# A diffusion block on eight cores: w_ada loads, row sums and probability buffers in another order

### Which function is being tuned?

```python
mod = silu(c) @ w_ada + b_ada                  # 6 vectors of 1,024 (shift, scale, gate, twice)
h = rms_norm(x) * (1 + sc1) + sh1              # the same for the context rows
p = h @ w_in                                   # 1,024 -> 2 x 512 conv, 3 x 512 q, k, v
conv = silu(layer_norm(depthwise_conv31(glu(p_conv))))
na = neighbourhood_attention(q, k, v, k_ctx, v_ctx, rpb)   # 8 heads of 64
x = x + gt1 * rms_norm(concat(conv, na) @ w_out)
h = rms_norm(x) * (1 + sc2) + sh2
s = (h @ w_q) . sub_keys                       # 8 heads, top 16 of 128 x 128 experts
x = x + gt2 * rms_norm(sum(g * gelu(h . u[idx]) * v[idx]))  # 128 rows of 8 KB per token
```

### What was edited?

The first two w_ada tiles are requested ahead of weight tile 6 and the next two sooner by two weight tiles. The sums 0, 1 and 2 run after taps 18, 21 and 24, the sums 3 to 6 between the steps of the layer norm, sum 7 after the first two heads' biased scores. Sums ahead of attention are eight and not nine, and one more tile is summed on VectorE (`ROW_SUMS` 14, was 13). The mean's matmul comes after the third q piece. The first turn of probabilities comes ahead of the last v piece. The turned probabilities have three buffers, and the row `g_post2` moves for that into the region of the output weights, so that it is loaded with `g_post1`.

```diff
+        g_post2 = wide.take(D)
+        PROBS = 3
-        probT = qkv.take(2, TT * P)
+        probT = qkv.take(PROBS, TT * P)
-        MODS_BEFORE_CENTRED = 2
+        MOD_AT_TAP = {18: 0, 21: 1, 24: 2}
         NADA = 2 * KD
-        EARLY = KD + 1
-        ROW_SUMS = NADA - 3
+        EARLY = KD
+        ROW_SUMS = NADA - 2
...
-            for m in range(ADAS):
+            for m in range(2):
+                load_mod(m)
+            for i in range(6, 10):
+                load_tile(i)
+            for m in range(2, ADAS):
+                load_mod(m)
                 for i in range(6 + 2 * m, 8 + 2 * m):
                     load_tile(i)
-                load_mod(m)
...
-            sp.dma_start(g_post2[:], io["g_rows"][1]).then_inc(own_in, 16)
             load_tile(19)
-            for m in range(ADAS, EARLY + ADAS):
+            for m in range(ADAS, KD + 1 + ADAS):
                 load_mod(m)
             sp.wait_ge(piece_mm, len(pieces))
             sp.dma_start(g_post1, io["g_rows"][0]).then_inc(grow_in, 16)
+            sp.dma_start(g_post2, io["g_rows"][1]).then_inc(grow_in, 16)
...
-            for m in range(EARLY + ADAS, NADA):
+            for m in range(KD + 1 + ADAS, NADA):
                 load_mod(m)
-                if m == NADA - 2:
+                if m == NADA - 3:
                     load_query_weights(1)
...
-                if t == 1:
+                if t == 2:
                     pe.wait_ge(conv_summed, 1)
                     mean_of(0, mean_mm)
...
             scores(1)
+            turn_probs(0)
             project_v(CA + 2)
-            turn_probs(0)
             turn_probs(1)
...
             conv_deviation()
+            swish_conv()
             read_piece(spread)
-            swish_conv()
...
-                if u >= 2:
-                    act.wait_ge(out_mm, u - 1)
+                if u >= PROBS:
+                    act.wait_ge(out_mm, u - PROBS + 1)
...
+                if tap in MOD_AT_TAP:
+                    add_mod(MOD_AT_TAP[tap])
...
             channel_sum(conv)
-            for m in range(MODS_BEFORE_CENTRED):
-                add_mod(m)
-            split_weights(len(tiles) - 1)
+            add_mod(3)
             v.wait_ge(mean_mm, 1)
...
-            for m in range(MODS_BEFORE_CENTRED, EARLY):
-                if m == 4:
-                    v.wait_ge(sq_done, 1)
-                    channel_sum(conv_sq)
-                add_mod(m)
+            split_weights(len(tiles) - 1)
+            add_mod(4)
+            v.wait_ge(sq_done, 1)
+            channel_sum(conv_sq)
+            add_mod(5)
             v.wait_ge(cstd_done, 1)
...
+            add_mod(6)
...
             biased_scores(0)
             biased_scores(1)
+            add_mod(7)
             normalise(0)
             normalise(1)
```

More of the change, by code:

```diff
@@ L159, in build @@
         x_own = sb("x_own", D)
-        g_post2 = sb("g_post2_row", D)
         shift2 = sb("shift2", KD)
@@ L197, in build @@
         bias = [bias_a[:, h] if h < BIAS_A else bias_b[:, h - BIAS_A] for h in range(HEADS)]
-        qkv = region("qkv_reg", CA * KEYS + TT * D_NA + CA * OWN + 3 * KEYS + 2 * TT * P)
+        PROBS = 3
+        qkv = region("qkv_reg", CA * KEYS + TT * D_NA + CA * OWN + 3 * KEYS + PROBS * TT * P)
         k_sb = qkv.take(CA, KEYS)
@@ L714, in turn_probs @@
                 if u == 0:
-                    pe.wait_ge(act_read, len(by_act))
+                    pe.wait_ge(act_read, len(by_act) - 1)
                 if u >= 1:
@@ L743, in outputs @@
                         last = nc.tensor.matmul(bank(O_BANK)[HD * j:HD * j + HD, cols], v_sb[rows, b, d0:d0 + HD],
-                                                probT[rows, j, b * P:(b + 1) * P], start=(b == 0), stop=(b == TT - 1))
+                                                probT[rows, u % PROBS, b * P:(b + 1) * P], start=(b == 0), stop=(b == TT - 1))
                 last.then_inc(out_mm, 2)
@@ L750, in mix @@
                     pe.wait_ge(swished, CC)
+                    pe.wait_ge(act_read, len(by_act))
                 if k == 0 and h == 1:
@@ L961, in _ @@
                     take(i)
-                if n == number[("q", 2, OWN0)]:
+                if n == number[("v", 3, 0)]:
                     square_conv()
@@ L975, in copy_probs @@
                 act.wait_ge(prob_turned, u + 1)
-                if u >= 2:
-                    act.wait_ge(out_mm, u - 1)
-                nc.scalar.copy(probT[:, u % 2, 0:HALF], banks(PT_BANKS)[:, 0:HALF]).then_inc(pT_act, 1)
+                if u >= PROBS:
+                    act.wait_ge(out_mm, u - PROBS + 1)
+                nc.scalar.copy(probT[:, u % PROBS, 0:HALF], banks(PT_BANKS)[:, 0:HALF]).then_inc(pT_act, 1)
             def copy_out(g):
@@ L988, in _ @@
             read_piece(spread + 1)
-            read_piece(spread + 2)
             for g in range(1, PAIRS + 1):
@@ L993, in _ @@
                     probs(2 * g)
+                if g == 1:
+                    read_piece(spread + 2)
                 copy_probs(2 * g - 1)
@@ L1103, in gather @@
                     pool.wait_ge(col_mm, 1)
+                if n == 7:
+                    pool.wait_ge(gate_read, 4)
                 if n == PAIR_BUFS - 1:
@@ L1257, in copy_probs @@
                 v.wait_ge(prob_turned, u + 1)
-                if u >= 2:
-                    v.wait_ge(out_mm, u - 1)
+                if u >= PROBS:
+                    v.wait_ge(out_mm, u - PROBS + 1)
                 full = (TT - 1) * P
                 rows = last_rows(u)
-                nc.vector.tensor_copy(probT[:, u % 2, HALF:full], banks(PT_BANKS)[:, HALF:full])
-                nc.vector.tensor_copy(probT[rows, u % 2, full:full + P], banks(PT_BANKS)[rows, full:full + P]).then_inc(pT_dve, 1)
+                nc.vector.tensor_copy(probT[:, u % PROBS, HALF:full], banks(PT_BANKS)[:, HALF:full])
+                nc.vector.tensor_copy(probT[rows, u % PROBS, full:full + P], banks(PT_BANKS)[rows, full:full + P]).then_inc(pT_dve, 1)
             def gate_row(m):
@@ L1273, in gate_row @@
                 if m == 0:
-                    v.wait_ge(grow_in, 16)
-                    v.wait_ge(own_in, 32)
-                nc.vector.tensor_tensor(dst, src, (g_post1 if which == 0 else g_post2[:])[:, cols], ALU.mult).then_inc(gate_read, 1)
+                    v.wait_ge(grow_in, 32)
+                    v.wait_ge(own_in, 16)
+                nc.vector.tensor_tensor(dst, src, (g_post1 if which == 0 else g_post2)[:, cols], ALU.mult).then_inc(gate_read, 1)
             biased_scores(0)
             biased_scores(1)
+            add_mod(7)
             normalise(0)
```

### What does the profiler show before the change?

One profiled execution on the slowest core, in us unless ns is written; L12 is line 12 of the kernel. 1 busy time (PEld: TensorE's weight loads), 2 busy tenths in 40 slices (PEclk: granted clock), 3 DMA queues, 4 the chain that ended last, 5 costly groups with the idle time before them and its releaser, 6 DMA issues.

```text
span 628.2 us, 6013 instructions; the slowest of 8 cores (619.4 to 628.2 us)
## 1 busy us (share of the span) xinstructions
PE 469.3 (75%) x1892; PEld 234.5 (37%) x1892; DVE 372.1 (59%) x997; ACT 168.7 (27%) x402; POOL 124.4 (20%) x139
## 2 busy tenths in 40 slices
PE   2468899997998667677696687687766777577765
PEld 0037655554555642243252343234322222222322
DVE  0059899987864966555655555555555654444434
ACT  1168542235514121311311311221131121111113
POOL 2000000000000333232232232332323232222200
PEclk9997999999999898898897998888979788988888
DMA  8993988397999699999999999999999999999991
GB/s 226 347 312 118 299 275 251 117 318 278 310 323 336 216 297 345 331 343 343 337 334 343 336 328 347 336 340 332 335 346 340 339 341 340 330 340 340 345 339 71
DMA packets 30289, 191.94 MB, mean 306 GB/s; under 512 B 3313, under 2 KB 3569, under 8 KB 9649
## 3 DMA queue, kind: packets, MB, share of 16 engines
q0 software_dynamic: 18432, 134.23, 62.9%
q1 hardware_dynamic: 11826, 57.34, 28.2%
HBM read 191.03 MB, written 0.52 MB: 305 GB/s over the span
## 4 chain that ended last, share of the span: by engine, by line
DMA 54%; PE 18%; DVE 18%; issue 4%; ACT 3%; SPq 2%; POOL 0%; DVEq 0%; ACTq 0%
DMA ada_reg<-in_peer_uv,idx 44%; PE ps L843 10%; DMA wide_reg<-in_w_in_t 5%; DVE conv_reg L1205 5%; DMA wide_reg<-in_peer_uv,idx 4%; DVE macc L1191 2%; PE ps L758 2%; DMA ada_reg<-in_w_ada 2%; DVE wide_reg L1132 2%; DVE wide_reg L1512 1%; DVE wide_reg L1154 1%; PE ps L818 1%; PE ps L610 1%; SPq L497 1%; PE ps L743 1%
## 5 line engine op out<-in xcount | busy, mean ns | idle before, releaser
L1512 DVE CUSTOM_DVE_ANT_0 wide_reg<-wide_reg,ps 128x1024 f32<-128x1024 f32 x63 | 77.0, 1222 | 86.5 <-DMA wide_reg<-in_peer_uv,idx 86.5
L1108 POOL DMA_INDIRECT ada_reg<-in_peer_uv,idx x52 | 48.9, 940 | 310.6 <-DVE idx L1452 207.2
L1512 DVE CUSTOM_DVE_ANT_0 wide_reg<-ada_reg,ps 128x1024 f32<-128x1024 f32 x52 | 63.5, 1221 | 67.6 <-DMA ada_reg<-in_peer_uv,idx 67.4
L1057 ACT ACTIVATE conv_reg<-conv_reg 128x2 f32<-128x2 f32 (+1 forms) x65 | 13.3, 205 | 292.9 <-DVE conv_reg L1512 292.9
L843 PE MATMUL ps<-ada_reg,conv_reg 128*128 128x512 f32 x112 | 60.2, 687 | 32.3 <-ACT conv_reg L1051 30.9
L843 PE MATMUL ps<-wide_reg,conv_reg 128*128 128x512 f32 x120 | 68.4, 719 | 20.2 <-ACT conv_reg L1051 20.2
L1108 POOL DMA_INDIRECT wide_reg<-in_peer_uv,idx x63 | 59.0, 937 | 113.7 <-PE ps L843 112.3
L843 PE MATMUL ps<-wide_reg 128*128 128x512 f32 x132 | 69.7, 677 | 14.7 <-ACT wide_reg L1051 14.7
L610 PE MATMUL ps<-wide_reg 128*128 128x158 bf16 (+2 forms) x480 | 56.7, 281 | 7.1 <-DVE wide_reg L1154 4.2
L843 PE MATMUL ps<-ada_reg,wide_reg 128*128 128x512 f32 x96 | 44.2, 603 | 15.9 <-ACT wide_reg L1051 15.9
L843 PEld LDWEIGHTS ps<-wide_reg 128*128 128x128 f32 x132 | 28.5, 222 | 56.6 <-issue 34.7
(11 more groups left out here) (206 smaller groups left out, 554.9 us busy)
## 6 DMA issues: line engine op xcount, KB each, us to landing
ada_reg<-in_w_ada SPq DMA_DIRECT2D x20, 1024.0 KB, 9.2
wide_reg<-in_w_in_t SPq DMA_DIRECT2D x20, 512.0 KB, 6.7
wide_reg<-in_w_out SPq DMA_DIRECT2D x4, 1024.0 KB, 14.1
qkv_reg<-in_wq_t SPq DMA_DIRECT2D x4, 1024.0 KB, 22.0
slab_reg<-in_xs SPq DMA_DIRECT2D x6, 512.0 KB, 23.1
qkv_reg<-in_w_ada SPq DMA_DIRECT2D x3, 1024.0 KB, 22.4
slab_reg<-in_wq_t SPq DMA_DIRECT2D x3, 1024.0 KB, 13.2
slab_reg<-in_bias SPq DMA_DIRECT2D x5, 288.0 KB, 8.1
```

Of the source, the lines that this page charges most:

```text
L1057: nc.scalar.activation(gelu[:, cols], dots[:, cols], ACT.Gelu_apprx_tanh).then_inc(gelu_done, 1)
L1108: pool.indirect_dma_start(uv_buf[n % PAIR_BUFS], None, io["peer_uv"], bass.IndirectOffsetOnAxis(ap=idx[:, n:n + 1], axis=0)).then_inc(uv_i ...
L1512: nc.vector.tensor_tensor_reduce(prod, uv_buf[n % PAIR_BUFS][:, 0:D], banks(Y_BANKS), 1.0, 0.0, ALU.mult, ALU.add, dots[:, n:n + 1]).then_ ...
```

### What were the times without the change?

| | before |
|---|---|
| time, median of 3 | 629.68 us (628.04 to 649.7) |
| the profiled execution | 630.0 us, span 628.2 us on the slowest core |
| cores | 619.4 to 628.2 us, granted clock 0.919 to 0.933 |
| busy share of the span | PE 75%, DVE 59%, ACT 27%, POOL 20% |
| DMA | 191.94 MB, mean 306 GB/s |
| chain that ended last | DMA 54%, PE 18%, DVE 18% |

### What was predicted before the run?

How early the gathers start was taken to bound the kernel. The gain ahead of attention was expected to be lost behind it, with column sums 5 to 6 us later: 629.7 + 5 = 635 us; predicted 634 us, 80% between 624 and 641.

### Faster or slower?

The edit cost 1.8% of the run time.

The changed kernel takes 640.18 us (639.89 to 640.45, 4 runs); the kernel before, run beside it, 629.83 us. The ratio is 1.0178, with a 95% interval of 1.0163 to 1.0192: 10.35 us slower by the medians, where 4.3 us were forecast. Some executions were disturbed and are some per cent longer: the ratios leave them out, they are in the medians of 629.83 us (one of four), 630.86 us (one of 19) and 630.88 us (two of ten; 630.42 us without them), and of the second experiment, where they are two of four (661.5 and 660.7 us), the two other times are given.

What follows compares the result with a forecast made beforehand.

Steps and rivals of the forecast that it cites:

- the late request: Inside attention: w_out requested at about 163 us, where it was 154.07 us, with 1.5 MB more in front.
- the step from the late request to the end: Behind w_out's request: 11 MiB take 34 us, last w_ada tile lands near 199 us, last column sums 5 to 6 us later.
- the 335 GB/s: Load rate from w_out's request to the last w_ada tile, read from slices 11 and 12: 11 MiB in 34 us.
- a faster outcome: TensorE does not hold attention back, w_out lands in time, 7 to 9 us reach the gathers: about 621 us; over 2% faster: 0.04.
- The tail: End of the load queue: last w_ada tile lands near 199 us; query weights behind it still loading when the gathers start.
- the predicted price: At the last column sums and their copy, which stood at 194.38 us: 5 to 6 us later.
- the steady 340 GB/s: From slice 14 to the end: DMA moves about 340 GB/s, so shifts in routing move the end one for one.
- the predicted mechanism: Behind attention's start: the last w_ada tile lands late, near 199 us, delaying the last column sums 5 to 6 us.
- the gain ahead of attention: Before the scores: VectorE's 9.70 us wait goes; about 7 us sooner by VectorE alone, counted as 4 to 5 us.
- the earlier w_ada tiles: Among the taps: fifth w_ada tile requested some 20 us sooner, VectorE's 9.70 us wait goes; no cost counted.
- TensorE, not VectorE, paces the stretch ahead of attention: Before the scores: TensorE busy nine tenths, mean waits for one more v and q piece; 7 us cut to 4 to 5.

Runs made afterwards that it cites:

- the second experiment: Kernel before, with only w_ada tile 13 requested ahead of the output weights and not behind them: 641.61 and 640.3 us, against 630.86 us.

### Why the direction was right and the size wrong

- **The main cause, shown.** The output weights were requested 12 us later, because SyncE issues loads in program order and they stand behind the ninth w_ada load, whose buffer is free only after a sum that now runs inside attention. TensorE, which takes its matmuls in program order too, then stood 11.0 to 14.5 us on the eight cores at the first product with them. With that one w_ada load put behind the output weights the changed kernel took 630.88 us instead of 640.18 us, level with the 630.86 us of the kernel before (ratio 1.0006, 0.9988 to 1.0025). With the same hold put into the kernel before, and nothing else, that took 641.6 and 640.3 us instead of 630.86 us.

- **Right: the late request.** The prediction said that the output weights would be requested at about 163 us, where they had been at 154.07 us. The cores requested them at 162.2 to 166.7 us.

- **Wrong: the step from the late request to the end.** The prediction took it as a delay of the queue alone, let the last w_ada tile land near 199 us, and put the price, 5 to 6 us, on the column sums that read this tile. The price was paid at the head of the queue, not at its tail. In the kernel before, the first of the output weights landed 7.4 us after its request in the mean of the cores, at 159.6 us, 6.0 us ahead of the first product with them, which stood at 165.6 us, in the midst of attention. After the change it was requested 11.8 us later and, with 2 MiB of other loads requested just ahead of it, took 10.9 us to land; together that is far more than the slack. On core 1 TensorE got it 13.5 us after the request of the w_ada tile ahead of it (165.34 to 178.86 us); these 3.1 MB came at 233 GB/s, on the eight cores at 225 to 301 GB/s, not at the 335 GB/s that the prediction reckoned with. It had read these 335 GB/s from slices that show 323 and 336. That the output weights land before they are needed stood in the prediction only as a condition of a faster outcome; what it costs if they do not was left at nothing.

- **The tail, as it came.** On core 1 the last w_ada tile was requested only at 197.0 us, as its buffer too waits for a sum, and landed at 204.97 us, not near 199 us (the prediction's own 34 us from 163 us would make it 197 us). That was just as the late output projection ended: the column sums start at 204.60 us, and the weight load for the last tile waited 0.3 us. On three other cores these sums waited 0.2 to 0.6 us. So the predicted price was close to nothing here, as the longer wait covered it.

- **Where the loss lies.** By the means of the cores: TensorE was 3.2 us sooner ready for the first product with the output weights and waited 12.7 us for them, so this product started 9.5 us late (175.1 against 165.6 us). From there to the end of the projection another 1.3 us went, and that end was 10.8 us late; the first indices were 11.1 us late, the time 10.35 us. That a delay of the routing reaches the end almost one for one was right; the steady 340 GB/s behind it begin a slice later than the prediction read, as slice 14 shows 297.

- **The direction was right in part by luck.** With that one w_ada load put behind the output weights, the output projection ended 3.5 us earlier than before, and now the column sums did wait for the last two w_ada tiles (3.8 us in all on the slowest core, which got the last at 193.16 us). The first indices came at 210.1 us, against 209.9 us before, and the kernel took 630.88 us. So the predicted mechanism exists, but in this run it took back the gain and no more; the slowdown came from the wait that the prediction had not priced.

- **Wrong: the gain ahead of attention.** The prediction let the scores start 4 to 5 us sooner, as VectorE's wait of 9.70 us for a w_ada tile goes. The fifth w_ada tile was requested 14.6 us sooner in the mean of the cores, where some 20 us were forecast, and that wait went. But TensorE's first scores started 1.2 us later, at 139.6 us for 138.4 us in the mean of the cores. In the kernel before, TensorE ran from 75 us to the scores without a wait on every core, so there was nothing for it to gain there. TensorE's waits lay inside attention, 4.4 us in the mean, all but 0.6 us of them for VectorE, and these went: less the 1.2 us, that is the 3.2 us at the first product with the output weights. Which part of the change took them away was not tried.

- **A term put at nothing: the earlier w_ada tiles.** Requesting two w_ada tiles of 1 MB ahead of weight tile 6 held that tile back: 11.45 us from request to landing on the slowest core, where it took 3.9 us on the slowest core before, and VectorE waited 3.5 us for its split. With the w_ada tiles back behind the weight tiles, and the output weights in time, the scores started at 138.2 us, where with the w_ada tiles ahead they started at 139.4 us, and the kernel took 628.65 us, 1.8 us less. The forecast counted the earlier tiles as a gain and gave them no price.

- **Right in part: TensorE, not VectorE, paces the stretch ahead of attention.** In the kernel after it runs on without a wait from 74.30 us to the end of the first outputs on core 1, and the 7 us that VectorE alone would have saved were not had. The prediction saw this limit and took off too little for it.

### What carries over to other kernels?

When a change moves the event that frees a buffer, follow the load that waits for that buffer and then every load behind it in the same queue, and for each ask when its first reader comes up in its engine's program order. Here the price was set by the first tile that was read late, and once that one came in time, by the last. A wait that an engine loses is a gain only where another engine was waiting for it: look for the waits of the engine that paces the stretch. A stretch in which the load queue moves next to nothing (2 GB/s here) while an engine is about to need a load is the sign of a held request; the cure is to put the load whose condition is already met ahead of the one that must wait, here a change of one loop bound in two places, which gave the loss back.

### What did the runs show of the hardware?

TensorE's granted clock was 1.00 from 157 to 167 us, while it was busy 7.91 of 10 us, and 0.52 from 167 to 180 us, where it stood waiting for the output weights; 0.5 is the level of 1.2 GHz. It did not come back with the first product: the first four matmuls took 3.75 us where four such take 1.98 us, and the next turn of probabilities 1.70 us where it takes 0.93 us. That is 2.5 us more for these two on this core (1.77 + 0.77), of which 1.7 us were left at the end of the output projection (24.8 us from the first product to that end, 23.1 us on the same core before). With the same hold put into the kernel before, the first four took 3.42 us. The Trainium skill, page "TensorE: Matmul & The Clock Gate", section "Part 1: The HAM clock gate", says that "the default state is throttled, and activity releases the throttle"; the trace agrees, with 1.00 ahead of the wait, 0.52 in it and 1.00 again from 187 to 204 us, where TensorE was busy throughout.

The eight cores run the same program on equal shapes, and yet the wait was between 11.0 and 14.5 us: the four cores that requested the output weights at 162.2 to 163.3 us got the first of them 9.1 to 10.1 us later and waited 11.0 to 11.9 us, the four that did so at 164.4 to 166.7 us got it 11.9 to 12.7 us later and waited 13.8 to 14.5 us. A late request was thus paid twice; why was not tried.
